# High weights first, and halved weight tiles: a change to the order in which TensorE consumes split weights

## The chip, the cores and the metric

The kernel runs on the 8 cores of one Trainium2 chip. Every core runs the same program on its own frames; no core waits for another inside the program. A time is the device time of the slowest core, in microseconds (us). The engines of a core are TensorE (PE; its weight loads PEld), VectorE (DVE), ScalarE (ACT), GpSimd (POOL) and SyncE (SP), which here issues every DMA.

## The reference

One step of a hybrid streaming layer, for 512 new frames with 16 learned frames ahead of them and for 8 running streams of 16 frames. All arrays are fp32, D_MODEL is 1024 and D_FF 4096.

```python
hin = rmsnorm(x, g_pre_mix);  z = hin @ w_in            # q, k, v, o, gates i and f, ca, cb, gm, gc
(C1, n1, m1), hm = mlstm_sequence(carry, (q, k, v, it, lf), n_lead)
branch_m = (headnorm(hm) * g_headnorm * sigmoid(o)) @ w_branch_m
u = ca * sigmoid(cb);  cv = silu(layernorm(depthwise_conv(u)))
branch_c = cv @ w_branch_c
merged = sigmoid(gm) * branch_m + sigmoid(gc) * branch_c
x = x + rmsnorm(merged @ w_out, g_post_mix)
hf = square(relu(rmsnorm(x, g_pre_ffn) @ w_ff1)) @ w_ff2
x = x + rmsnorm(hf, g_post_ffn)
```

## The kernel before, in words

**Units and tiles.** Each core computes 80 frames of its own (64 of the prompt, 16 of a running stream), and for the mLSTM state also keys and values of the earlier frames. The weights come in 38 units of two tiles each, in the order of the list `UNITS`: k with v, the convolution inputs, q, o and the gates (units 0 to 15), then the branch products `wc` (tiles 32 to 35) and `wm` (36 to 39), the output projection `wo` (40 to 43), the MLP's `f1` (44 to 59) and `f2` (60 to 75). A tile is 128 x 2048 fp32, 1 MiB: four blocks (index kk) of 128 rows by 512 columns. All cores read all tiles.

**The split.** TensorE multiplies in a format with a shortened mantissa (fp32r), so each fp32 operand is split into a high part, rounded to that format, and a low part, what is left. For a weight tile SP loads `RAW` (a ring of R = 7 slots); ACT writes the high part to `HI` (a ring of HR = 4; `hi`, L549); DVE writes the low part over the raw one (`LO` = `RAW` - `HI`, `lo`, L766). The inputs are split alike (`XPH` and `XPL`, `XOH` and `XOL`, `CVH`, `HMH`, `MH`, `HFH`, `FH` with their low parts). A product is three matmuls for each kk (`three`): input high by weight high, input low by weight high, input high by weight low. A tile so takes 12 matmuls of 512 columns on PE, all at L1113, which add up in one PSUM bank (`g`).

**Queues.** Each engine runs a list written out by hand. For each slot (a unit, or one chunk of frames of a `kv` unit) it does the steps `PRE[slot]`, then its part of the unit's product, then the steps `TAGS[slot]`. ACT and DVE split tiles one to two units ahead of PE. `load(n)` on SP waits until tile n - 7 is used up, and `hi(n)` on ACT until tile n - 4 is (semaphore `tile_done`). Steps named in the prediction: `tmg` (the merged branches are transposed on PE, which first needs DVE's product `GM` at L1089; ACT and DVE then split the result into `MH` and `ML`, L888, for `wo`); the sums of squares of a finished half of the `f2` result (`sums_of`: `QT` on ACT, L578, then `Z` on DVE, L1102, named WK in the rows); FS (L1107), the squared ReLU of an `f1` unit.

**Pieces.** `PIECES[n]` says in how many column ranges tile n is loaded and split: 4 for tiles 0 and 1, 2 for the last two, otherwise 1. Each range has its own DMA, ACT instruction and DVE instruction. PE waits on `w_lo` only, the count of low ranges done, since a low range follows its high one.

Of the kernel before, what the change touches and what calls it, by code (L numbers as in the profile page):

```python
# [27 lines left out]
KT = D // P  # L28
# [13 lines left out]
OWN = LP + LB  # L42
# [3 lines left out]
CL = P  # L46
# [21 lines left out]
NT = 2 * NU  # L68
AT = {x: i for i, x in enumerate(UNITS)}
KH = KT // 2  # L70
# [2 lines left out]
R = 7  # L73
HR = 4

PIECES = [4 if n < 2 else 2 if n >= NT - 2 else 1 for n in range(NT)]


SLOTS = [(i, c) for i, (kind, _) in enumerate(UNITS) for c in range(PC + 2 if kind == "kv" else 1)]
# [12 lines left out]
TAGS = {s: [] for s in range(len(SLOTS))}  # L92
# [84 lines left out]
def build(nc):  # L177
# [34 lines left out]
    XPH, at_xph = sb_at("XPH", [P, PC, KT, CL], R32)  # L212
# [97 lines left out]
    def sem(name):  # L310
        if name not in S:
            S[name] = nc.alloc_semaphore(name)
        return S[name]
# [26 lines left out]
    def gbank(use):  # L340
        return G[G_AT[use] % 2]
# [23 lines left out]
    def pieces_to(n):  # L365

        return sum(PIECES[0:n + 1])

# [25 lines left out]
    def sums_of(kind, j):  # L394

        if kind == "wo":
            return [(x, ("wo", x, 0), 2 * AT["wo", 1] + x + 1) for x in range(2)] if j else []
        return [(j // 4, ("f2", j, 0), 2 * AT["f2", j] + 2)] if kind == "f2" and j % 4 == 3 else []
# [31 lines left out]
    with nc.Block() as block:  # L430
# [327 lines left out]
        def _(dve):  # L758
# [297 lines left out]
            for s, (i, c) in enumerate(SLOTS):  # L1056
                kind, j = UNITS[i]
                use = (kind, j, c)
                parts(PRE[s])
                if kind == "kv" and c == S_REM:  # L1060

                    g_gone(dve, use)
                    if j:
                        V.inc(tt(ktok[0:REM, PC, :], ktok[0:REM, PC, :], QT[0:REM, 0:DH], ALU.add))
                        V.link(stt(vws[0:REM, PC, 0:DH], QT[0:REM, DH:WN], colv[0:REM, PC, j:j + 1], vws[0:REM, PC, 0:DH],
                                   ALU.mult, ALU.add))
                    else:
                        V.link(tt(KV[0:REM, PC, 0:WN], KV[0:REM, PC, 0:WN], QT[0:REM, :], ALU.add))
                    dve.sem_inc(sem("rem"), 1)
                elif kind == "cab":  # L1070
                    dve.wait_ge(sem("sb"), j + 1)
                    if j:
                        t_there(dve, ("tu", j - 1, 0))
                    g_read(stt(UT[:, 0:DH], gbank(use)[0:OB, 0:DH], rs110, SB[:, 0:DH], ALU.mult, ALU.mult), use)
                    g_gone(dve, use)
                    dve.sem_inc(sem("ut"), 1)
                elif kind == "wc":
                    done(dve, i)
                    g_gone(dve, ("gc", 1, 0))
                    if j == 0:  # L1080
                        t_there(dve, ("lnback", 0, 1))
                    g_read(tt(MG[:, half(j)], gbank(use)[0:OWN, :], GC[:, half(j)], ALU.mult), use)
                elif kind == "wm":
                    done(dve, i)
                    g_gone(dve, ("gm", 1, 0))
                    for x in range(2):
                        g_gone(dve, ("wc", x, 0))

                    g_read(tt(GM[:, half(j)], gbank(use)[0:OWN, :], GM[:, half(j)], ALU.mult), use)  # L1089
                    g_gone(dve, use)  # L1090
                    dve.sem_inc(sem("mg"), 1)
                for half_, result, tiles in sums_of(kind, j):
                    dve.wait_ge(sem("gpm_in" if kind == "wo" else "gpf_in"), 16)
                    gain = GPM if kind == "wo" else GPF
                    if kind == "wo":

                        dve.wait_ge(sem("cvh"), 2)

                    dve.wait_ge(sem("zsq"), (2 if kind == "f2" else 0) + half_ + 1)
                    if half_:  # L1100
                        row_mean_square(*((13, 4) if kind == "wo" else (30, 10)), "zvar")
                    g_read(tt(Z[:, half(half_)], gbank(result)[0:OWN, :], gain[:, half(half_)], ALU.mult), result)  # L1102
                if kind == "f1":
                    g_gone(dve, use)
                    if j:
                        t_there(dve, ("tf", j - 1, 0))
                    tt(FS[:, :], FR[:, :], FR[:, :], ALU.mult).then_inc(sem("f_sq"), 1)  # L1107
                parts(TAGS[s])

        @block.tensor  # L1110
        def _(pe):
            def mm(o, w, x, start=True, stop=True):
                return pe.matmul(o, w, x, start=start, stop=stop)  # L1113
# [2 lines left out]
                n = i.shape[0]  # L1116
                return pe.transpose(o, i, ident[0:n, 0:n])  # L1117

            def weights(n, x=0):
                pe.wait_ge(sem("w_lo"), pieces_to(n) - PIECES[n] + x + 1)  # L1120
                return (w.rearrange("p (k e) -> p k e", k=KH) for w in (HI[:, n % HR, :], LO[:, n % R, :]))

            def three(o, xh, xl, wh, wlo, start, stop):

                mm(o, xh, wh, start, False)
                mm(o, xl, wh, False, False)
                return mm(o, xh, wlo, False, stop)

            def product(i, use, xh, xl, first=True, last=True, counted=True, between=None):

                bank = G[G_AT[use] % 2][0:xh.shape[2], :]
                if first:

                    wait(pe, f"g_read{G_AT[use] % 2}", G_AT[use] // 2)
                for x in range(2):
                    wh, wlo = weights(2 * i + x)
                    for kk in range(KH):
                        if PIECES[2 * i + x] == 2 and kk == KH // 2:
                            weights(2 * i + x, 1)
                        ins = three(bank, xh[:, KH * x + kk, :], xl[:, KH * x + kk, :], wh[:, kk, :], wlo[:, kk, :],  # L1140
                                    first and x == kk == 0, last and x == 1 and kk == KH - 1)
                    if counted:
                        ins.then_inc(sem("tile_done"), 1)
                    if x == 0 and between:
                        between()
                return ins

            def first_chunks(x, between):

                for c in range(2):  # L1150

                    pe.wait_ge(sem("xl"), chunk_parts(c, x))
                    wh, wlo = weights(x)
                    for kk in range(KH):
                        if c == 0 and kk and kk * PIECES[x] % KH == 0:
                            weights(x, kk * PIECES[x] // KH)
                        k = KH * x + kk
                        ins = three(gbank(("kv", 0, c))[0:CL, :], XPH[:, c, k, :], XPL[:, c, k, :], wh[:, kk, :], wlo[:, kk, :],
                                    k == 0, k == KT - 1)
                    if x == 1:  # L1160
                        ins.then_inc(sem("t_kv"), 1)
                    if c == 0:
                        between()

            def rest_product(i, use, between):

                bank = gbank(use)
                wait(pe, f"g_read{G_AT[use] % 2}", G_AT[use] // 2)
                for x in range(2):
                    wh, wlo = weights(2 * i + x)  # L1170
                    for kk in range(KH):
                        k = KH * x + kk
                        both = (bank[0:2 * REM, :], XR[:, k, :], wh[:, kk, :], k == 0, k == KT - 1)
                        high = (bank[0:REM, :], XR[:, k, R_HI], wlo[:, kk, :], False, False)

                        for args in (both, high) if k < KT - 1 else (high, both):
                            ins = mm(*args)
                    if x == 0:
                        between()
                ins.then_inc(sem("t_kv"), 1)  # L1180

            def halves(i, kind, j, xh, xl, between):

                for x in range(2):
                    use = (kind, x, 0)
                    if j == 0:

                        wait(pe, f"g_read{G_AT[use] % 2}", G_AT[use] // 2)
                    wh, wlo = weights(2 * i + x)
                    for kk in range(KH):  # L1190
                        k = KH * j + kk
                        ins = three(gbank(use)[0:OWN, :], xh[:, k, :], xl[:, k, :], wh[:, kk, :], wlo[:, kk, :],
                                    j == kk == 0, j == 1 and kk == KH - 1)
                    ins.then_inc(sem("tile_done"), 1)
                    if x == 0:
                        between()
# [171 lines left out]
            for s, (i, c) in enumerate(SLOTS):  # L1368
                kind, j = UNITS[i]
# [145 lines left out]
```

## Time and profile before

| | |
|---|---|
| median of 3 runs | 382.88 us (381.77 to 400.42) |
| the profiled execution: its own time, and its span | 381.14 us, 379.6 us (core 3, the slowest) |
| spans of the 8 cores | 377.8 to 379.6 us |
| PE busy | 365.7 us, 96% |
| DVE busy | 289.8 us, 76% |
| ACT busy | 245.7 us, 65% |
| DMA | 87.64 MB, 231 GB/s over the span |

The span runs from the first to the last instruction of a core; the execution's own time is 1.5 us more. Rows of the trace give a start in us from the span's start, a duration, the engine, the line, the operation with output and inputs and their shapes, a count, and in brackets the idle time of the engine before it with what ended that. Matmuls overlap, so that their pace is read from start to start: here 0.23 us for 512 columns.

### The profile page before, as it was taken

The numbers are of one execution on the slowest core, as the hardware profiler recorded it, in microseconds if no ns is written. First come the engines' busy times: TensorE is split into PE (matmuls) and PEld (weight loads), VectorE is DVE, ScalarE is ACT, GpSimd is POOL, SyncE is SP. The second block draws the span as 40 slices with busy tenths as digits, with TensorE's granted clock in tenths as the row PEclk, the third lists the DMA queues.
The fourth block names the chain that finished last, engine by engine and source line by source line (L and its number), as shares of the span: only waits on it lengthen the run. The fifth ranks groups of instructions, "written<-read, shape, count | busy, mean of one in ns | idle before, by whom it ended". The sixth has DMA issues, their size and how long they took to land.

```text
span 379.6 us, 5444 instructions; the slowest of 8 cores (377.8 to 379.6 us)
## 1 busy us (share of the span) xinstructions
PE 365.7 (96%) x1710; PEld 254.1 (67%) x1710; DVE 289.8 (76%) x318; ACT 245.7 (65%) x363; POOL 12.0 (3%) x19
## 2 busy tenths in 40 slices
PE   8999999999999999999999989999999999999793
PEld 6767776676668676777767765666666666666461
DVE  3859969975949970699359786999689998977862
ACT  2539567799419556796194759755668778765640
POOL 0030010000000000000000000000020000000000
PEclk9999999999999999999999999999999999999897
DMA  6999778999840097009994785999959999999941
GB/s 125 333 323 304 255 262 262 319 306 285 279 137 0 7 274 219 2 2 146 56 246 148 226 257 182 293 315 332 335 205 274 323 329 342 336 347 335 314 168 35
DMA packets 18611, 87.64 MB, mean 231 GB/s; under 512 B 5000, under 2 KB 5512, under 8 KB 9240
## 3 DMA queue, kind: packets, MB, share of 16 engines
q1 hardware_dynamic: 18584, 87.31, 76.0%
q8 instruction: 14, 0.23, 0.2%
q14 instruction: 13, 0.11, 0.1%
HBM read 84.62 MB, written 2.68 MB: 230 GB/s over the span
## 4 chain that ended last, share of the span: by engine, by line
PE 77%; DVE 7%; DMA 6%; issue 4%; ACT 3%; POOL 1%; SPq 1%; DVEq 0%; POOLq 0%; ACTq 0%
PE g L1113 64%; PE pair L1113 9%; DMA RAW<-wts 3%; DVE LO L766 3%; DMA WK<-xp 2%; PE t L1117 2%; PE t L1113 1%; DVE SS L787 1%; DVE XPL L781 1%; DVE XPR L773 1%; ACT WK L549 1%; ACT XPH L549 1%; POOL XOR L519 1%; ACT HI L549 1%; SPq L442 0%
## 5 line engine op out<-in xcount | busy, mean ns | idle before, releaser
L766 DVE TENSOR_TENSOR LO<-RAW,HI 128x2048 fp32r<-128x2048 f32 (+2 forms) x84 | 172.8, 2082 | 13.4 <-ACT HI L549 11.3
L549 ACT ACTIVATE HI<-RAW 128x2048 fp32r<-128x2048 f32 (+2 forms) x84 | 145.8, 1750 | 32.6 <-DMA RAW<-wts 20.9
L1113 PE MATMUL g<-HI,XOH 128*80 128x512 f32 (+2 forms) x128 | 51.9, 405 | 0.0
L1113 PE MATMUL g<-HI,XOL 128*80 128x512 f32 (+2 forms) x128 | 50.4, 394 | 0.0
L1113 PE MATMUL g<-LO,XOH 128*80 128x512 f32 (+2 forms) x128 | 50.3, 393 | 0.0
L1113 PE MATMUL g<-HI,XPH 128*128 128x512 f32 x96 | 39.9, 415 | 1.3 <-DVE LO L766 1.2
L1113 PE MATMUL g<-LO,XPH 128*128 128x512 f32 x96 | 37.9, 395 | 0.0
L1113 PE MATMUL g<-HI,XPL 128*128 128x512 f32 x96 | 37.9, 394 | 0.0
L646 ACT ACTIVATE WK<-U,cst_sb 128x64 f32<-128x64 f32 x124 | 31.1, 408 | 2.8 <-DVE CV L1001 2.8
L1113 PE MATMUL g<-HI,FH 128*80 128x512 f32 x64 | 26.1, 408 | 2.2 <-DVE LO L766 2.2
L1113 PEld LDWEIGHTS g<-LO,XOH 128*80 128x80 f32 (+2 forms) x128 | 21.0, 164 | 8.7
L1113 PEld LDWEIGHTS g<-HI,XOH 128*80 128x80 f32 (+2 forms) x128 | 21.0, 164 | 7.8
L1113 PEld LDWEIGHTS g<-HI,XOL 128*80 128x80 f32 (+2 forms) x128 | 21.0, 164 | 7.7
L1113 PE MATMUL g<-HI,FL 128*80 128x512 f32 x64 | 25.7, 402 | 0.0
L1113 PE MATMUL g<-LO,FH 128*80 128x512 f32 x64 | 25.4, 398 | 0.0
L1113 PE MATMUL g<-HI,HFH 128*80 128x512 f32 x64 | 25.3, 396 | 0.0
L1113 PE MATMUL g<-HI,HFL 128*80 128x512 f32 x64 | 25.0, 391 | 0.0
L1113 PE MATMUL g<-LO,HFH 128*80 128x512 f32 x64 | 25.0, 391 | 0.0
L1113 PEld LDWEIGHTS g<-HI,XPH 128*128 128x128 f32 x96 | 18.1, 188 | 7.8 <-issue 3.9
L705 ACT ACTIVATE KV<-g 128x256 f32<-128x256 f32 (+2 forms) x15 | 5.7, 381 | 26.3 <-PE g L1113 26.3
L1001 DVE TENSOR_REDUCE CV<-WK 128x80 f32<-128x2480 f32 x8 | 21.9, 2736 | 0.8
L1113 PEld LDWEIGHTS g<-LO,XPH 128*128 128x128 f32 x96 | 18.0, 188 | 4.2
(235 smaller groups left out, 517.9 us busy)
## 6 DMA issues: line engine op xcount, KB each, us to landing
RAW<-wts SPq DMA_DIRECT2D x72, 1024.0 KB, 8.7
RAW<-wts SPq DMA_DIRECT2D x8, 256.0 KB, 7.6
RAW<-wts SPq DMA_DIRECT2D x4, 512.0 KB, 13.4
CTD<-ctd SPq DMA_DIRECT2D x1, 1028.0 KB, 26.5
ctp_o<-CTP SPq DMA_DIRECT2D x4, 257.0 KB
ctd_o<-CTD SPq DMA_DIRECT2D x4, 257.0 KB
WK<-xp SPq DMA_DIRECT2D x4, 256.0 KB, 7.7
WK<-xo SPq DMA_DIRECT2D x1, 632.0 KB, 11.6
```

The lines of the kernel that those rows point to most:

```text
L519: g.tensor_tensor(o, raw, bc_k(vec("g_pre_mix"), KT, m), ALU.mult).then_inc(sem("xg_rest"), 1)
L549: act.activation(o, i, fn, **kw).then_inc(sem(name), 1)
L646: ins = act.activation(prod[1][:, 0:LP, w], U[:, h, w:w + LP], ACT.Copy, scale=cw[:, h, w:w + 1])
L705: act.activation(ktok[rs_, c_, :], bank[rs_, 0:DH], ACT.Copy)
L766: tt(LO[:, s, c], RAW[:, s, c], HI[:, n % HR, c].bitcast(F32), ALU.subtract).then_inc(sem("w_lo"), 1)
L773: tt(XPR[:, c, ks], raw_p[:, c, ks], bc_k(vec("g_pre_mix", ks.start, n), n, CL), ALU.mult).then_inc(sem("xg"), 1)
L781: tt(lo_, v, hi_.bitcast(F32), ALU.subtract).then_inc(sem("xl"), 1)
L787: dve.tensor_reduce(SS[:, o], x.rearrange("p k t -> p t k"), AX.X, ALU.add).then_inc(sem("ss"), 1)
L1001: dve.tensor_reduce(CV[:, h, :], prod[h % 2], AX.X, ALU.add).then_inc(sem("cv"), 1)
L1113: return pe.matmul(o, w, x, start=start, stop=stop)
L1117: return pe.transpose(o, i, ident[0:n, 0:n])
```

## The change

First, PE takes each tile in two passes: for all four kk the two matmuls with the high weight, then for all four the one with the low weight. It waits on `w_hi` ahead of the first pass and on `w_lo` ahead of the second. Second, from tile 32 on (`wc`) each tile is loaded and split in two halves of 1024 columns. Third, at unit `f2` 3 DVE does its `TAGS` (the low part of tile 70, the first of `f2` 5) ahead of the sum `Z`, not behind it.

```diff
-PIECES = [4 if n < 2 else 2 if n >= NT - 2 else 1 for n in range(NT)]
+PIECES = [4 if n < 2 else 2 if n >= 2 * AT["wc", 0] else 1 for n in range(NT)]
...
+                if kind == "f2" and j == 3:
+                    parts(TAGS[s])
                 for half_, result, tiles in sums_of(kind, j):
...
-                parts(TAGS[s])
+                if kind != "f2" or j != 3:
+                    parts(TAGS[s])
...
-            def weights(n, x=0):
-                pe.wait_ge(sem("w_lo"), pieces_to(n) - PIECES[n] + x + 1)
+            def weights(n):
                 return (w.rearrange("p (k e) -> p k e", k=KH) for w in (HI[:, n % HR, :], LO[:, n % R, :]))
...
-            def three(o, xh, xl, wh, wlo, start, stop):
-                mm(o, xh, wh, start, False)
-                mm(o, xl, wh, False, False)
-                return mm(o, xh, wlo, False, stop)
+            def part_there(name, n, kk):
+                if kk * PIECES[n] % KH == 0:
+                    pe.wait_ge(sem(name), pieces_to(n) - PIECES[n] + kk * PIECES[n] // KH + 1)
+
+            def tile_products(n, o, xh, xl, start, stop):
+                wh, wlo = weights(n)
+                for kk in range(KH):
+                    part_there("w_hi", n, kk)
+                    mm(o, xh[:, kk, :], wh[:, kk, :], start and kk == 0, False)
+                    mm(o, xl[:, kk, :], wh[:, kk, :], False, False)
+                for kk in range(KH):
+                    part_there("w_lo", n, kk)
+                    ins = mm(o, xh[:, kk, :], wlo[:, kk, :], False, stop and kk == KH - 1)
+                return ins
```

`product`, `first_chunks` and `halves` call `tile_products` for each tile in place of their loops over `three`. `rest_product` (a few frames of the `kv` units) keeps its order and its wait.

On PE, the first tile of `wc` 0 stood before as follows (CVH and CVL are the input's parts, HI and LO the weight's; the semaphores waited for are in brackets):

```order
L1113 MATMUL g<-HI,CVH 80x512 [waits cvl,g_read0,w_lo]
L1113 MATMUL g<-HI,CVL 80x512
L1113 MATMUL g<-LO,CVH 80x512
L1113 MATMUL g<-HI,CVH 80x512
L1113 MATMUL g<-HI,CVL 80x512
L1113 MATMUL g<-LO,CVH 80x512
```

On PE, the same tile now (it is a halved one):

```order
L1117 MATMUL g<-HI,CVH 80x512 [waits cvl,g_read0,w_hi]
L1117 MATMUL g<-HI,CVL 80x512
L1117 MATMUL g<-HI,CVH 80x512
L1117 MATMUL g<-HI,CVL 80x512
L1117 MATMUL g<-HI,CVH 80x512 [waits w_hi]
L1117 MATMUL g<-HI,CVL 80x512
L1117 MATMUL g<-HI,CVH 80x512
L1117 MATMUL g<-HI,CVL 80x512
L1117 MATMUL g<-LO,CVH 80x512 [waits w_lo]
L1117 MATMUL g<-LO,CVH 80x512
L1117 MATMUL g<-LO,CVH 80x512 [waits w_lo]
L1117 MATMUL g<-LO,CVH 80x512
```

The four matmuls with the low weight moved behind the eight with the high one, and their waits with them.

On DVE, from `wc` 0 to the second `tmg`, the difference is this piece:

```order
 L1082 TENSOR_TENSOR WK<-g,GC 80x512
-L766 TENSOR_TENSOR LO<-RAW,HI 128x2048 x2
+L766 TENSOR_TENSOR LO<-RAW,HI 128x1024 x4
 L865 SCALAR_TENSOR_TENSOR HML<-t,cst_sb,HMH 128x80 x2
 L1082 TENSOR_TENSOR WK<-g,GC 80x512
-L766 TENSOR_TENSOR LO<-RAW,HI 128x2048 x2
+L766 TENSOR_TENSOR LO<-RAW,HI 128x1024 x4
 L1089 TENSOR_TENSOR GM<-g,GM 80x512
-L766 TENSOR_TENSOR LO<-RAW,HI 128x2048 x2
+L766 TENSOR_TENSOR LO<-RAW,HI 128x1024 x4
 L888 TENSOR_TENSOR ML<-t,MH 128x320
```

Nothing moved there; each low part became two instructions.

On DVE, around the sum of `f2` 3, this stood before:

```order
L891 TENSOR_TENSOR FL<-t,FH 128x320 [waits fh]
L766 TENSOR_TENSOR LO<-RAW,HI 128x2048 [waits w_hi] x5
L1102 TENSOR_TENSOR WK<-g,GPF 80x512 [waits gpf_in,zsq]
L766 TENSOR_TENSOR LO<-RAW,HI 128x2048 [waits w_hi] x4
L766 TENSOR_TENSOR LO<-RAW,HI 128x1024 [waits w_hi] x4
```

On DVE, at the same place now:

```order
L891 TENSOR_TENSOR FL<-t,FH 128x320 [waits fh]
L766 TENSOR_TENSOR LO<-RAW,HI 128x1024 [waits w_hi] x12
L1105 TENSOR_TENSOR WK<-g,GPF 80x512 [waits gpf_in,zsq]
L766 TENSOR_TENSOR LO<-RAW,HI 128x1024 [waits w_hi] x10
```

One tile's low part (tile 70) went from behind the sum to ahead of it: six tiles stand there where five stood.

## Rows read from the trace of the kernel before

**Rows 1.** The page, busy time of PE with share and instructions.
```profile
PE 365.7 (96%) x1710; PEld 254.1 (67%) x1710; DVE 289.8 (76%) x318; ACT 245.7 (65%) x363; POOL 12.0 (3%) x19
```

**Rows 2.** PE's waits on core 3: who for whom, us, times, longest.
```profile
PE g L1113 <- DVE LO L766: 3.5, 4, 2.2
```

**Rows 3.** PE's timeline at the start, core 3.
```profile
45.48 0.95 PE L1113 MATMUL pair<-ones,SS 128*128 128x1 f32 x8 [0.52 <-DVE SS L787]
```

**Rows 4.** PE's timeline from `f2` 4's end to its last matmul, core 3.
```profile
352.58 0.39 PE L1113 MATMUL g<-LO,FH 128*80 128x512 f32 x1
355.14 0.69 PE L1113 MATMUL g<-HI,FH 128*80 128x512 f32 x1 [2.17 <-DVE LO L766]
...
358.72 0.39 PE L1113 MATMUL g<-HI,FH 128*80 128x512 f32 x1
...
372.98 0.39 PE L1113 MATMUL g<-LO,FH 128*80 128x512 f32 x1
```

**Rows 5.** Busy time in a stretch of core 3; the third last is PE's clock.
```profile
356.00:359.00 3.00, 3.00 (x10) 1.82 (x9) 3.00 (x2) 1.81 (x2) 0.00 (x0) 0.61 0.92 238
```

**Rows 6.** ACT's timeline, then DVE's, ahead of that wait, core 3.
```profile
349.52 1.92 ACT L549 ACTIVATE HI<-RAW 128x2048 fp32r<-128x2048 f32 x1 [2.07 <-DMA RAW<-wts]
351.35 0.57 ACT L578 ACTIVATE QT<-g 80x512 f32<-80x512 f32 x1
...
352.11 0.69 DVE L1102 TENSOR_TENSOR WK<-g,GPF 80x512 f32<-80x512 f32 x1 [2.26 <-ACT QT L578]
352.72 6.74 DVE L766 TENSOR_TENSOR LO<-RAW,HI 128x2048 fp32r<-128x2048 f32 x3
```

**Rows 7.** Cores' spans; then the same wait on core 0 and on core 5.
```profile
core 3: 379.6 us, clock 0.990
...
core 5: 378.4 us, clock 0.997
...
355.22 0.43 PE L1113 MATMUL g<-HI,FH 128*80 128x512 f32 x1 [1.47 <-DVE LO L766]
...
355.40 0.43 PE L1113 MATMUL g<-HI,FH 128*80 128x512 f32 x1 [0.93 <-DVE LO L766]
```

**Rows 8.** DVE's groups by form: count, busy us, mean ns; idle before.
```profile
L766 DVE TENSOR_TENSOR LO<-RAW,HI 128x2048 fp32r<-128x2048 f32 x72 | 163.0, 2284 | 10.1 <-ACT HI L549 8.0 <-DVE UT L1074 0.8 <-DVE GM L1089 0.5
...
L766 DVE TENSOR_TENSOR LO<-RAW,HI 128x1024 fp32r<-128x1024 f32 x4 | 4.6, 1222 | 0.0
```

**Rows 9.** DVE's timeline, two whole tiles; then one whole tile and four halves.
```profile
243.61 4.48 DVE L766 TENSOR_TENSOR LO<-RAW,HI 128x2048 fp32r<-128x2048 f32 x2
...
360.27 6.84 DVE L766 TENSOR_TENSOR LO<-RAW,HI 128x2048 fp32r<-128x2048 f32 x5 [0.81 <-ACT HI L549]
```

**Rows 10.** DVE's timeline from `gc` 1 to `wo` 0, core 3.
```profile
234.88 4.52 DVE L766 TENSOR_TENSOR LO<-RAW,HI 128x2048 fp32r<-128x2048 f32 x2 [0.26 <-DVE sm L975]
...
253.44 0.68 DVE L1089 TENSOR_TENSOR GM<-g,GM 80x512 f32<-80x512 f32 x1
...
258.79 0.48 DVE L888 TENSOR_TENSOR ML<-t,MH 128x320 fp32r<-128x320 f32 x1
```

**Rows 11.** PE's timeline in `wc` 0, `wm` 1 and `wo` 0, core 3.
```profile
237.34 0.43 PE L1113 MATMUL g<-HI,CVH 128*80 128x512 f32 x1 [0.20 <-DVE LO L766]
...
254.17 0.40 PE L1113 MATMUL g<-LO,HMH 128*80 128x512 f32 x1
254.59 0.42 PE L1113 MATMUL t<-cst_sb,WK 80*128 80x80 f32 x2
...
259.64 0.43 PE L1113 MATMUL g<-HI,MH 128*80 128x512 f32 x1 [0.30 <-DVE ML L888]
```

**Rows 12.** Busy time in two stretches, as rows 5; the last two are DMA.
```profile
363.00:365.00 2.00, 2.00 (x11) 1.26 (x10) 2.00 (x3) 1.44 (x2) 0.00 (x0) 1.00 1.00 389
300.00:320.00 20.00, 20.00 (x100) 13.28 (x99) 19.02 (x14) 15.33 (x14) 0.00 (x0) 1.00 1.00 338
```

**Rows 13.** ACT's timeline, the last half tile, core 3.
```profile
364.62 1.06 ACT L549 ACTIVATE HI<-RAW 128x1024 fp32r<-128x1024 f32 x1 [0.16 <-DMA RAW<-wts]
```

More of the change, by code:

```diff
@@ L1135, in product @@
                 for x in range(2):
[L1136 to L1141, printed above, removed]
+                    ks = slice(KH * x, KH * x + KH)
+                    ins = tile_products(2 * i + x, bank, xh[:, ks, :], xl[:, ks, :], first and x == 0, last and x == 1)
                     if counted:
@@ L1152, in first_chunks @@
                     pe.wait_ge(sem("xl"), chunk_parts(c, x))
[L1153 to L1159, printed above, removed]
+                    ks = slice(KH * x, KH * x + KH)
+                    ins = tile_products(x, gbank(("kv", 0, c))[0:CL, :], XPH[:, c, ks, :], XPL[:, c, ks, :], x == 0, x == 1)
                     if x == 1:
@@ L1169, in rest_product @@
                 for x in range(2):
+                    pe.wait_ge(sem("w_lo"), pieces_to(2 * i + x))
                     wh, wlo = weights(2 * i + x)
@@ L1188, in halves @@
                         wait(pe, f"g_read{G_AT[use] % 2}", G_AT[use] // 2)
[L1189 to L1193, printed above, removed]
+                    ks = slice(KH * j, KH * j + KH)
+                    ins = tile_products(2 * i + x, gbank(use)[0:OWN, :], xh[:, ks, :], xl[:, ks, :], j == 0, j == 1)
                     ins.then_inc(sem("tile_done"), 1)
```

## The prediction

> **What bounds the kernel now.** I read the page first: PE is busy 365.7 of 379.6 us [rows 1], so whatever helps must shorten what PE waits for, or its clock. The list of PE's waits comes next: all that the split of weights costs it is 3.5 us, in four waits, the longest 2.2 us [rows 2]. Then I went along PE's timeline and looked for starts more than 0.23 us apart. After 46 us there are few such places. Three have to do with this change: 0.20 us at 237, two small ones at 254 and 260 [rows 11], and the long one at 355 [rows 4]. In the last stretch the DMA engines are full (share 1.00 at 338 GB/s from 300 to 320 us [rows 12]), so landings set a second bound there, close behind PE.
>
> **The long wait.** On core 3 the last matmul of `f2` 4 starts at 352.58 and the first of `f2` 5 at 355.14 [rows 4]: 2.56 us where 0.23 is the pace, 2.3 lost. Then PE does 9 matmul starts in the 3.58 us up to 358.72, where the pace makes it 2.07: 1.5 us more, because the granted clock has dropped (0.61 of full speed in the mean of 356 to 359 [rows 5], that is, the 1.2 GHz level for part of it). The cause stands on ACT and DVE [rows 6]: the high part of tile 70 starts at 349.52, when its DMA has landed; ACT's sum, queued behind it, starts at 351.35; DVE's sum at 352.11, after 2.26 us of idling; and the low part of tile 70, queued behind that, only at 352.72. It ends at 355.0, and PE starts.
>
> Other cores lose less there and keep their clock: 1.47 us on core 0, 0.93 on core 5 [rows 7], plus about 0.16 of start-up that the idle time doesn't count. So the 379.6 us of core 3 hold 3.8 us of this, core 5's 378.4 us about 1.1.
>
> **The change part by part.**
>
> *Two passes, and the moved sum, at 355.* PE now asks for the high part of tile 70 first. That is done at 351.44 (349.52 + 1.92 [rows 6]), and PE comes at 352.81 (352.58 + 0.23): no wait. The low part is asked for eight matmuls later, at 352.81 + 8 x 0.23 = 354.65. With the sum out of the way DVE starts it at 351.5 and ends at 353.8. So the wait goes, and with it the drop of the clock: 3.8 us on core 3, 1.6 on core 0, 1.1 on core 5. Either edit alone would nearly do: with the two passes but the old place of the sum, the low part at 355.0 would be 0.35 us late. The sum itself, now 2.3 us later on DVE, is needed only after the last matmul, 20 us on.
>
> *What is late next.* Landings. The last half tile reaches ACT at 364.62 [rows 13]; its high part takes 1.06 us, and behind that PE has at least four high and four low matmuls to do, 1.84 us: 367.5. PE's own work from 352.81 is 72 matmuls, 16.6 us: it would end at 369.4 on core 3. So PE stays the bound by some 1.5 to 2 us, and the full gain at 355 reaches the end.
>
> *Two passes elsewhere.* The 0.20 us at 237 (low part of tile 33 [rows 11]) goes as well, 0.35 from start to start. At the start of the program PE's two waits for quarter tiles shrink, but PE stops at 45.48 for a sum of squares on DVE [rows 3], whose chain the change leaves as it was; what PE saves ahead of it adds to that wait. I count 0 for it, bounds 0 and -0.3. The number of matmuls, their shapes and so PE's 0.23 us stay; the added waits cost nothing either, by the last two tiles, which are halved and so have two waits each already: from 358.72 to 372.98 there are 62 starts, 0.230 us apart [rows 4].
>
> *Halves on DVE.* 42 tiles get a second instruction. One tile of 2048 takes 2.284 us, a half 1.222 [rows 8]: 0.16 us more for a tile if each is paid in full. But they overlap: two whole tiles take 4.48 us, so the second starts 2.20 us after the first; and one whole tile with four halves takes 6.84 us, so a half starts (6.84 - 2.20 - 1.22) / 3 = 1.14 us after the one before it [rows 9]. Two halves then cost 2.28, 0.08 us more than a whole tile. I take 0.08, with 0.16 as the other end; as the five ran on without a gap, 0.08 is the nearer row.
>
> The Trainium skill speaks against halving here: VectorE: DVE Perf Modes, section "The TRN2 errata — SBUF-src ops pay a fixed extra latency per instruction", says that many small tiles pay that latency once for each tile. Its formula for a `tensor_tensor` of N elements, (N + 151) / 0.96 ns, gives 2291 and 1224 ns, as the rows do, and so 0.16 us for each tile by this page. By the row on five instructions half of that is hidden behind the neighbour.
>
> *Where that lands.* From 234.88 to 259.27 DVE goes through nine whole tiles with no idle time but fixed hand-overs, and at its end PE waits for it twice [rows 10, 11]. The product `GM` starts at 253.44, behind seven of the tiles; PE is free for `tmg` at 254.40 and starts at 254.59. `ML` ends at 259.27, behind all nine, and PE starts `wo` at 259.64. So DVE's extra time is PE's here: 7 x 0.08 = 0.56 us at `GM`, 9 x 0.08 = 0.72 in all by `ML`. The 0.35 us saved at 237 only let PE arrive earlier at a wait that DVE sets. From 260 on PE is 0.7 us later than before (1.4 by the other end). Behind it, ahead of the MLP, DVE has slack again: in `f1` it is busy 19.02 us of 20 [rows 12], and two more overlaps of 0.08 for each unit of 5.8 us make that 19.6. PE has no wait there now, and with the later need for low parts it has 1.84 us more room.
>
> *Halves on ACT and in the DMA.* ACT is busy 65% of the span [rows 1], a half can start while the other is still coming, and tile 70's high part is done 1.4 us before PE wants it: 0. SP issues 42 more DMAs, but where landings count the DMA engines have work queued and don't wait for an issue: 0. The rate of half tiles: from 363 to 365 only halves are under way, at 389 GB/s against 338 of whole tiles [rows 12]. So I count 0 for the transfer too.
>
> **Sum.** Core 3: 379.6 - 3.8 + 0.7 = 376.5. Core 5, which has least to win: 378.4 - 1.1 + 0.7 = 378.0, now the slowest; core 0 falls by 0.9. The slowest core goes from 379.6 to 378.0, so 1.6 us. The profiled execution took 381.14 us, 1.7 below the median of the runs; carried over, 382.88 - 1.6 gives 381.3. The lowest run shown is 1.1 below the median, so that the median itself may stand 1 us off.
>
> **The rivals.**
>
> *Halves cost DVE nothing that counts.* If the hand-over were hidden wholly, core 5 would end at 377.3 and the gain would be 2.3 us: 380.6. For it: the overlap of rows 9 already hides half. Against: the stretch before 260 has no idle time in which the rest could vanish.
>
> *Each instruction pays in full.* With 0.16 us a tile, `ML` is 1.4 us late, and in `f1` DVE needs 19.02 + 0.32 x 3.4 = 20.1 us of 20, so it becomes the bound there for another 0.3 us. Core 5 ends at 378.4 - 1.1 + 1.4 + 0.3 = 379.0: 0.6 us less than before, 382.3. For it: both mean durations. Against: the starts.
>
> *Half tiles move more slowly.* The DMA engines are full at 300 us [rows 12] and the last half lands at 364.6 [rows 13]: 21 tiles of 3.1 us. PE's lead over the landings is about 1.5 us; if a tile takes 0.07 us (2.3%) longer than now, landings become the bound, and at 0.15 us (4.8%) all the gain is gone. At 10% it is 21 x 0.31 = 6.5 us, less the lead of 1.5 and the gain of 1.6: 3.4 us slower than before, 386.3. For it: each tile has twice as many rows to move, of 4 KiB instead of 8. Against: 389 GB/s in rows 12, though of a short stretch, in which other cores are also near their end.
>
> The Trainium skill, DMA: Bandwidth & Descriptors, section "Rules for kernel authors", asks for 1 MiB or more in a DMA for the best rate, which a half tile falls short of. By that page this rival is the likely one; the row of halves speaks for the other side.
>
> **Chances.** The forecast 0.55 (381.3, with its own range 380 to 382), free halves 0.15 (380.6), full price 0.17 (382.3), slower transfers 0.08 (over 382.9, at 10% 386.3), something else 0.05. Leaving out the far part of the last two, and with 1 us either way for the median, the range is 378.8 to 384.8. A measurement of this kernel tells about 2% (7.7 us) from no change: faster would be below 375.2, for which no case here is enough; slower above 390.5, which only the far end of slower transfers reaches. So 0.02, 0.94 and 0.04.
>
> **What the profile of the changed kernel would show.** PE's wait for `LO` at `f2` 5 is gone on every core and no core has a clock below 1.00 after 350 us; if a wait of over 0.3 us stands there, the order of DVE was read wrongly. `tmg` and `wo` 0 start later by 0.5 and 0.7 us than before, with PE waiting for `GM` and `ML`; if they don't, halves are free. Pairs of halves on DVE start 2.28 us apart. The DMA rate from 300 us on stays near 338 GB/s; if it is under 331, landings bind, and PE waits for `HI` instead. I would be wrong above all if a new wait for `HI` appears in `f2`, or if another engine's queue, ACT's above all, falls behind with its doubled instructions.

## The result, and the profile after

The changed kernel takes 395.36 us in the median of 7 runs (388.92 to 411.84), the kernel before 382.88 on the same chip. The forecast was 381.3, at most 384.8: it is wrong, and on the other side of no change. Of the seven runs two (405.71 and 411.84) have a die at a lower clock, three (395.08 to 395.55) lie 1.6% or more above the quickest with no core's clock below 0.98, and only 391.09 and 388.92 us are compared with the runs of before. Their ratio is 1.0224, with a 95% interval from 1.0184 to 1.0264. So the change costs at least some 2.2%, or 8.5 us of 381.

The profiled execution took 391.09 us. The spans of the cores, 377.8 to 379.6 us before, now lie 9.7 us apart (the list of cores, the quickest and the slowest; core 5 took 378.4 before [rows 7]):

```profile
core 1: 379.8 us, clock 0.994
...
core 5: 389.5 us, clock 0.992
```

On the page PE has its 1710 matmuls as before and is busy 367.8 us against 365.7 [rows 1]; the span is 9.9 us longer than that of [rows 7]'s core 3. The DMA engines move the same bytes at 225 GB/s in place of 231, and a half tile takes 12.6 us from its issue to its landing, a whole one 9.0:

```profile
span 389.5 us, 5924 instructions; the slowest of 8 cores (379.8 to 389.5 us)
...
PE 367.8 (94%) x1710; PEld 252.9 (65%) x1710; DVE 293.9 (75%) x360; ACT 252.0 (65%) x405; POOL 10.9 (3%) x19
...
DMA packets 24662, 87.68 MB, mean 225 GB/s; under 512 B 5672, under 2 KB 6184, under 8 KB 20664
...
RAW<-wts SPq DMA_DIRECT2D x88, 512.0 KB, 12.6
RAW<-wts SPq DMA_DIRECT2D x30, 1024.0 KB, 9.0
```

The list of PE's waits on core 5 (engine and line, whom it waited for: us, times, longest) answers to [rows 2]. The waits for `LO` are down to 0.3 us; in their place stand waits for `HI` (2.6 of the 4.2 us in `f2`, the rest at the start of the program), for the squared ReLU FS, and for the sums WK behind `wo`:

```profile
PE g L1117 <- ACT HI L549: 4.2, 8, 1.4
PE t L1121 <- DVE FS L1110: 2.9, 3, 1.1
PE t L1121 <- DVE WK L1012: 2.6, 2, 2.4
...
PE g L1117 <- DVE HML L865: 0.7, 1, 0.7
...
PE g L1117 <- DVE ML L888: 0.4, 1, 0.4
PE g L1117 <- DVE LO L766: 0.3, 1, 0.3
```

**Where the time went.** Core 5 of both kernels, by the start of the first matmul of each product on PE's timeline, us:

| | `wc` 0 | `wo` 0 | `f1` 0 | `f2` 0 | end of last matmul | span |
|---|---|---|---|---|---|---|
| before | 235.60 | 261.01 | 280.08 | 326.09 | 372.17 | 378.4 |
| after | 235.36 | 261.37 | 283.57 | 333.30 | 383.31 | 389.5 |

Up to `wo` 0 the branch products take 0.60 us more than before (26.01 against 25.41), near the 0.7 that was forecast for DVE. Then `wo` takes 3.1 us more, `f1` 3.7 and `f2` 3.9.

**What changed there** is seen in stretches of core 5 (busy time of each engine, then PE's clock, the DMA engines' share and GB/s). Before, from 240 to 277 us, then after from 240, 300 and 320 on; [rows 12] have 338 for 300 to 320 before:

```profile
240.00:277.00 37.00, 36.66 (x178) 24.15 (x176) 32.60 (x30) 23.00 (x20) 0.54 (x1) 1.00 0.99 324
```

```profile
240.00:277.00 37.00, 35.62 (x175) 23.76 (x173) 31.06 (x36) 23.75 (x29) 0.00 (x0) 1.00 1.00 277
...
300.00:320.00 20.00, 20.00 (x99) 13.13 (x98) 17.85 (x21) 13.55 (x17) 0.00 (x0) 1.00 0.99 268
320.00:345.00 25.00, 22.06 (x101) 13.78 (x100) 19.17 (x21) 16.50 (x20) 0.00 (x0) 1.00 0.99 315
```

The engines that move the data are as full as before (0.99 to 1.00), but in the same time they move 14.5% less: 277 GB/s against 324. All 8 cores show it from 240 to 277: 275 to 290 after, 317 to 331 before. From 300 to 320 three cores are still slow (268 to 289), the others have 314 to 325, and from 320 on all have 315 to 347, where before they had 338 to 346.

**How late landings reach PE.** At the end of `wo`, on ACT, then DVE, then PE (start, duration, and in brackets the idle time and what ended it):

```profile
273.06 1.06 ACT L549 ACTIVATE HI<-RAW 128x1024 fp32r<-128x1024 f32 x1 [2.11 <-DMA RAW<-wts]
275.02 1.06 ACT L549 ACTIVATE HI<-RAW 128x1024 fp32r<-128x1024 f32 x1 [0.90 <-DMA RAW<-wts]
275.98 0.58 ACT L578 ACTIVATE QT<-g 80x512 f32<-80x512 f32 x1
...
276.75 0.69 DVE L1105 TENSOR_TENSOR WK<-g,GPM 80x512 f32<-80x512 f32 x1 [4.29 <-ACT QT L578]
...
275.35 1.99 PE L1117 MATMUL t<-QD 128*128 128x256 f32 x8
279.73 0.47 PE L1121 MATMUL t<-cst_sb,WK 80*128 80x80 f32 x4 [2.39 <-DVE WK L1012]
```

The tile that lands late is of `f1`, and PE doesn't want it yet. But ACT's list has its high part ahead of the sum of the finished `wo` result; the sum waits, DVE's next step waits for the sum, and PE has nothing to do for 2.4 us. It is the pattern of [rows 6], now at another place. The other cores wait there 0.4 to 3.7 us.

The wait has a second price, as at 355 in the kernel before [rows 5]: behind it core 5's granted clock is 0.50 of full speed, the 1.2 GHz level, for over 3 us (PE's clock is the third last number):

```profile
281.00:284.00 3.00, 3.00 (x9) 2.29 (x8) 2.33 (x6) 3.00 (x6) 0.50 (x1) 0.50 0.86 339
```

So it is on cores 0, 2, 4 and 6, which waited 2.2 to 3.7 us; cores 1, 3 and 7 keep their clock, though core 7 waited 2.6. From the first of these transposes to the first matmul of `f1` the three cores take 2.97 us each, the five 3.38 to 4.01. On core 4 `f1` itself then takes 47.4 us against 46.3 on the three, without a wait for FS. By this the clock costs about 1 to 1.8 us on each of the five, an estimate from these times.

On core 5 the pattern comes three times more, twice in `f1` and once at the beginning of `f2`, with FR on ACT behind a late half, and FS behind that (on the other cores PE waits 0.3 us at most for FS):

```profile
322.94 1.06 ACT L549 ACTIVATE HI<-RAW 128x1024 fp32r<-128x1024 f32 x1 [0.20 <-DMA RAW<-wts]
323.90 0.67 ACT L754 ACTIVATE FR<-g,st 80x512 f32<-80x512 f32 x1
...
324.74 0.69 DVE L1110 TENSOR_TENSOR FS<-FR 80x512 f32<-80x512 f32 x1 [2.91 <-ACT FR L754]
...
325.72 0.47 PE L1121 MATMUL t<-cst_sb,FS 80*128 80x80 f32 x4 [1.11 <-DVE FS L1110]
```

In `f2`, where the lead is used up, PE waits for `HI` itself, six times from 0.15 to 0.85 us, 2.6 in all; the first and the last long one:

```profile
357.81 0.43 PE L1117 MATMUL g<-HI,FH 128*80 128x512 f32 x1 [0.85 <-ACT HI L549]
...
371.68 0.43 PE L1117 MATMUL g<-HI,FH 128*80 128x512 f32 x1 [0.78 <-ACT HI L549]
```

### The profile page after: what moved, and what is told of

Its sections match the earlier page's. It is cut to its first block, busy times and chain, and to the rows that moved or that the text cites. A ratio compares the mean times of both kernels' runs of the same rounds, so it can differ in the third digit from the quotient of the medians.

```text
span 389.5 us, 5924 instructions; the slowest of 8 cores (379.8 to 389.5 us)
## 1 busy us (share of the span) xinstructions
PE 367.8 (94%) x1710; PEld 252.9 (65%) x1710; DVE 293.9 (75%) x360; ACT 252.0 (65%) x405; POOL 10.9 (3%) x19
## 4 chain that ended last, share of the span: by engine, by line
PE 64%; DMA 15%; DVE 6%; issue 5%; ACT 5%; SPq 2%; POOL 1%; DVEq 0%; ACTq 0%; POOLq 0%
PE g L1117 53%; DMA RAW<-wts 13%; PE pair L1117 9%; DMA WK<-xp 2%; DVE LO L766 2%; ACT HI L549 2%; PE t L1121 1%; SPq L442 1%; DVE SS L787 1%; SPq L446 1%; ACT WK L549 1%; POOL XOR L519 1%; PE t L1117 1%; ACT QT L578 1%; DVE XPR L773 0%
## 5 line engine op out<-in xcount | busy, mean ns | idle before, releaser
L766 DVE TENSOR_TENSOR LO<-RAW,HI 128x1024 fp32r<-128x1024 f32 (+2 forms) x126 | 177.2, 1439 | 13.7 <-ACT HI L549 11.2
L549 ACT ACTIVATE HI<-RAW 128x1024 fp32r<-128x1024 f32 (+2 forms) x126 | 152.4, 1235 | 42.5 <-DMA RAW<-wts 32.1
L1117 PE MATMUL g<-LO,XOH 128*80 128x512 f32 (+2 forms) x128 | 34.8, 393 | 0.0
L1117 PE MATMUL g<-LO,XPH 128*128 128x512 f32 x96 | 26.7, 396 | 0.4 <-DVE LO L766 0.3
L1117 PEld LDWEIGHTS g<-HI,XPL 128*128 128x128 f32 x96 | 18.1, 189 | 3.6
L1117 PE MATMUL g<-LO,FH 128*80 128x512 f32 x64 | 17.4, 393 | 0.0
## 6 DMA issues: line engine op xcount, KB each, us to landing
RAW<-wts SPq DMA_DIRECT2D x88, 512.0 KB, 12.6
WK<-xo SPq DMA_DIRECT2D x1, 632.0 KB, 12.6
```

The source lines that it names most:

```text
L549: act.activation(o, i, fn, **kw).then_inc(sem(name), 1)
L766: tt(LO[:, s, c], RAW[:, s, c], HI[:, n % HR, c].bitcast(F32), ALU.subtract).then_inc(sem("w_lo"), 1)
```

## The experiments

All ratios are to the kernel before, run beside them on the same chip, with their 95% intervals. "Rate" is of all 8 cores from 240 to 277 us, GB/s; "landing" is the median from issue to landing of a half tile (of a whole one where loads are not halved). In "halves in `f2`" the tiles of that stretch are still whole.

| run | DMAs per tile, rows, pitch | split in halves | ratio | spans | rate | landing |
|---|---|---|---|---|---|---|
| before | 1, 8 KiB, 8 KiB | no | 1 | 377.8 to 379.6 | 317 to 331 | 8.7 |
| after | 2, 4 KiB, 8 KiB | yes | 1.0224 | 379.8 to 389.5 | 275 to 290 | 12.6 |
| whole tiles | 1, 8 KiB, 8 KiB | no | 0.9962 [0.9942, 0.9982] | 375.5 to 379.6 | 318 to 331 | 8.6 |
| halved splits | 1, 8 KiB, 8 KiB | yes | 0.9961 [0.9930, 0.9991] | 376.4 to 378.2 | 317 to 328 | 8.7 |
| halved loads | 2, 4 KiB, 8 KiB | no | 1.0331 [1.0279, 1.0383] | 379.5 to 389.6 | 278 to 295, one core 320 | 12.9 |
| halves apart | 2, 4 KiB, 4 KiB | yes | 0.9978 [0.9963, 0.9993] | 376.5 to 378.3 | 304 to 315 | 9.0 |
| halves by partitions | 2, 8 KiB, 8 KiB | no | 1.1345 [1.1314, 1.1377] | 408.8 to 431.7 | 220 to 226 | 21.4 |
| pitch 12 KiB | 2, 4 KiB, 12 KiB | yes | 0.9935 [0.9914, 0.9957] | 376.3 to 377.9 | 305 to 316 | 8.7 |
| pitch 8.5 KiB | 2, 4 KiB, 8.5 KiB | yes | 1.0009 [0.9988, 1.0030] | 377.7 to 379.9 | 303 to 318 | 9.9 |
| passes alone | 1, 8 KiB, 8 KiB | no | 0.9968 [0.9944, 0.9993] | 375.9 to 379.9 | 313 to 331 | 8.7 |
| moved sum alone | 1, 8 KiB, 8 KiB | no | 0.9991 [0.9971, 1.0010] | 377.0 to 379.5 | 316 to 333 | 9.3 |
| halves in `f2` | 2 from tile 60, 4 KiB, 8 KiB | from 60 | 1.0088 [1.0054, 1.0121] | 377.0 to 382.6 | 325 to 334 | 15.9 |

The first four ran together and ask which half of "halves" costs the time, the DMA's or the engines'.

**Whole tiles.** The two passes and the moved sum, no more halves than before.

```diff
-PIECES = [4 if n < 2 else 2 if n >= 2 * AT["wc", 0] else 1 for n in range(NT)]
+PIECES = [4 if n < 2 else 2 if n >= NT - 2 else 1 for n in range(NT)]
```

> The two passes and the moved sum, with no tile halved beyond the last two, as before. Theory A (the transfers of half rows cost the time): the loss is gone, the wait of 0.9 to 2.2 us at f2 5 too, and the slowest core gains 2.3 us: about 380, ratio 0.990 to 0.997, DMA rate from 300 to 320 us back at 338 GB/s. Theory B (ACT and DVE pay for twice as many instructions): the same time, as these are gone too. Theory C (the two passes or the moved sum themselves cost time): stays near the changed kernel, 389 to 391, ratio about 1.02.

Measured 378.99 us, 0.9962. Without the halves the change is a gain. Core 5 from 240 to 277:

```profile
240.00:277.00 37.00, 35.91 (x180) 24.02 (x178) 32.48 (x28) 22.26 (x21) 0.54 (x1) 1.00 1.01 331
```

**Halved splits.** One DMA for a tile; ACT and DVE split it in halves.

```diff
+LOADS = [4 if n < 2 else 2 if n >= NT - 2 else 1 for n in range(NT)]
...
-                for x in range(PIECES[n]):
+                for x in range(LOADS[n]):
...
```

> As the changed kernel, but each tile from 32 on is loaded by one DMA of 1 MiB; ACT and DVE still split it in two halves. Theory A (transfers of half rows): fast, about 381, ratio 0.993 to 1.000, because only the 0.6 to 0.7 us of DVE's doubled instructions ahead of wo 0 are left; rate 338 GB/s from 300 to 320 us. Theory B (instructions): as slow as the changed kernel, ratio about 1.02.

Measured 379.4 us, 0.9961: the added instructions are not the cause.

**Halved loads.** The reverse: two DMAs, ACT and DVE split the tile whole (`PIECES` as before, `LOADS` as the changed `PIECES`).

> The other way round: each tile from 32 on comes by two DMAs of 128 rows of 4 KiB, and ACT and DVE split it whole when both are there. Theory A (transfers of half rows): as slow as the changed kernel or slower, 389 to 394, ratio 1.02 to 1.03, rate from 240 to 277 us near 278 GB/s where whole tiles have 325. Theory B (instructions): about 380, ratio 0.990 to 0.997.

Measured 393.77 us, 1.0331. The whole loss is in the loads. Whether a split that needs both halves adds to it can't be told: the runs lie between 391.18 and 396.16 us, five of the changed kernel's between 388.92 and 395.55. One core, 2, kept 320 GB/s from 240 to 277 us, and its `wo` and `f1` took 19.05 and 46.34 us as with whole tiles; the other seven had 278 to 295. Core 5:

```profile
240.00:277.00 37.00, 35.17 (x176) 23.39 (x175) 32.08 (x27) 21.82 (x20) 0.54 (x1) 1.00 1.00 291
```

**Halves apart.** As the changed kernel, but the two halves of a tile lie one behind the other in memory, so that each DMA reads 512 KB without gaps; they are in an array of their own, `wth`. Number, size and row length of the DMAs are those of the changed kernel.

```diff
-sp.dma_start(RAW[:, n % R, a:b], wts[n, :, a:b])...
+sp.dma_start(RAW[:, n % R, a:b], wts[n, :, a:b] if n < NH else wth[n - NH, x])...
```

> As the changed kernel, but the halved tiles lie in memory half by half, so that each DMA reads 512 KiB in one piece; before, its rows of 4 KiB lay 8 KiB apart. Theory A1 (it is the gaps between the rows): the rate is back at 325 to 338 GB/s, 380 to 382, ratio 0.993 to 1.000. Theory A2 (it is the shorter row or the smaller DMA): still slow, 388 to 392, ratio about 1.02, rate from 240 to 277 us near 278 GB/s.

Measured 380.14 us, 0.9978. So neither 4 KiB rows, nor 512 KB in a DMA, nor twice as many DMAs cost the time: what costs it is where the rows lie. A little of the rate stays away (304 to 315 GB/s where whole tiles have 318 to 331, and 320 to 329 from 320 to 345 us where they have 341 to 347), which this kernel's time doesn't show. Core 5:

```profile
240.00:277.00 37.00, 35.38 (x174) 23.39 (x172) 32.87 (x38) 23.32 (x31) 0.54 (x1) 1.00 1.00 314
```

The next runs ask what about the place it is: the gaps as such, or the pitch.

**Pitch of 12 KiB.** As the changed kernel, with the halved tiles in `wth` and 4 KiB behind each row that are never read.

```diff
-    wts, wif = din("wts", (NT, P, TW)), ...
+    wts, wth, wif = din("wts", (NH, P, TW)), din("wth", (NT - NH, P, TW + 1024)), ...
```

> The changed kernel with one thing different: from tile 32 on a row of a tile takes 12 KiB of memory in place of 8, of which the last 4 KiB are never read. Each half tile is read as 128 rows of 4 KiB, 12 KiB apart. If gaps as such cost the time, or that each region of memory is opened twice, it stays at the changed kernel's ratio, 1.02 to 1.03, with 275 to 290 GB/s from 240 to 277 us. If it is the pitch of 8 KiB, by which all rows of a half fall on the same part of the memory's channels, a pitch of 12 KiB spreads them: ratio 0.995 to 1.003 and 305 GB/s or more.

Measured 379.58 us, 0.9935. The gaps are wider than in the changed kernel, the rows of a tile are still read in two halves, and the loss is gone. So it isn't the gaps as such; the pitch of 8 KiB is what is left of them. Core 5:

```profile
240.00:277.00 37.00, 35.61 (x175) 23.66 (x173) 32.90 (x40) 23.61 (x30) 0.54 (x1) 1.00 0.99 307
```

**Pitch of 8.5 KiB.** The same with 512 bytes (`TW + 128`).

> As the run with a pitch of 12 KiB, but with 512 bytes behind each row: a pitch of 8.5 KiB. If gaps as such cost the time: 1.02 to 1.03, 275 to 290 GB/s from 240 to 277 us. If it is the alignment of the pitch: between the changed kernel and 0.997, nearer to the lower end the finer the memory is interleaved; over 300 GB/s if 512 bytes are enough to spread the rows, no change if the interleaving is coarser than 4 KiB.

Measured 381.64 us, 1.0009: 512 bytes bring back the rate of this stretch, too, and nearly all of the time. Core 5:

```profile
240.00:277.00 37.00, 35.61 (x174) 23.51 (x172) 32.92 (x41) 23.39 (x31) 0.54 (x1) 1.00 0.99 311
```

What is left against 12 KiB is in `f2`, which takes 46.2 to 46.9 us on the 8 cores, there 44.6 to 45.0. PE waits for `HI` in it, 1.2 us on the slowest core, 3 (1.6 us more stand at the start of the program, where the run with 12 KiB has up to 1.7):

```profile
359.45 0.43 PE L1118 MATMUL g<-HI,FH 128*80 128x512 f32 x1 [0.54 <-ACT HI L550]
...
362.13 0.43 PE L1118 MATMUL g<-HI,FH 128*80 128x512 f32 x1 [0.64 <-ACT HI L550]
```

Two things besides the pitch differ between these runs and the slow ones. All three that lost nothing or little have the halved tiles in `wth`, and none has them there at a pitch of 8 KiB; the changed kernel has them in one array with the whole tiles. And the pitches of 12 and 8.5 KiB ran on another chip than "halved loads" and "halves apart", and halves at 8 KiB did not run on it. That the place of the rows in memory costs the time is shown, since "halves apart" and "halved loads" ran side by side; that of the place it is the pitch is the likeliest reading, with the array as a rival that was not tried.

**Halves by partitions.** Each tile in two DMAs of 64 partitions, 8 KiB rows, no gaps; split whole.

```diff
+r = slice(x * P // 2, (x + 1) * P // 2)
+sp.dma_start(RAW[r, n % R, :], wts[n, r, :])...
...
```

> Each tile from 32 on comes in two DMAs of 512 KB, but halved by partitions: 64 rows of 8 KiB each, one block of memory without gaps; ACT and DVE split it whole. If the gaps between the 4 KiB rows cost the time (what the four runs before point to), this is like whole tiles: ratio 0.995 to 1.000, and 315 GB/s or more from 240 to 277 us. If two DMAs for a tile cost it, or a DMA of half the size, it stands at 1.02 to 1.03 with 280 to 290 GB/s there. A third way: a DMA of 64 partitions reaches only half of the ports into SBUF at a time, and the rate falls for that reason, to below 300 GB/s; then the ratio is above 1.01 although no gap is there.

Measured 433.35 us, 1.1345. This is the outcome of the third way of the expectation, far beyond the bounds that it gave (below 300 GB/s, a ratio above 1.01); the ports that it gives as the reason are shown by no run. Core 5:

```profile
240.00:277.00 37.00, 32.65 (x151) 21.25 (x150) 26.53 (x20) 17.11 (x13) 0.00 (x0) 0.95 1.02 225
```

The DMA engines are full and move 225 GB/s. Against "halves apart", with blocks of the same size and as free of gaps, what differs is that a DMA writes 64 partitions in rows of 8 KiB and not 128 in rows of 4 KiB; 8 KiB rows into 128 partitions ran at 317 to 331. That it is the partitions is argued from this, not tried by itself.

The last three go back to the other edits, and to how long the loss lasts.

**Passes alone.** "Whole tiles" with DVE's sum at its old place:

```diff
-                if kind == "f2" and j == 3:
-                    parts(TAGS[s])
...
-                if kind != "f2" or j != 3:
-                    parts(TAGS[s])
+                parts(TAGS[s])
```

> The two passes alone: whole tiles from 32 on, DVE's sum at its old place. If the order of the matmuls is what removes the stall at the first tile of f2 5, PE waits for the low part there 0.2 to 0.5 us in place of 1 to 2.3, and the ratio is 0.995 to 0.999, as with the moved sum. If the moved sum does it, the wait stays at 1 us or more on some core and the ratio is 0.999 to 1.001.

Measured 380.13 us, 0.9968. On cores 4, 5 and 6 PE waits 0.39 to 0.58 us for the low part at `f2` 5, on the others not at all. On core 6, DVE's low part behind the sum, then PE's second pass:

```profile
354.13 4.48 DVE L766 TENSOR_TENSOR LO<-RAW,HI 128x2048 fp32r<-128x2048 f32 x2
...
356.55 1.12 PE L1113 MATMUL g<-LO,FH 128*80 128x512 f32 x4 [0.58 <-DVE LO L766]
```

**The moved sum alone.** The reverse of this edit in the kernel before, and nothing else.

```diff
+                if kind == "f2" and j == 3:
+                    parts(TAGS[s])
                 for half_, result, tiles in sums_of(kind, j):
...
-                parts(TAGS[s])
+                if kind != "f2" or j != 3:
+                    parts(TAGS[s])
```

> The moved sum alone: tiles and matmul order as before, only DVE's low part of tile 70 ahead of the sum at f2 3. By the prediction's working either edit alone nearly removes the stall: here the low part is there 1.92 + about 2.3 us after the high part starts, some 1.2 us earlier than before, so that a core that waited 2.3 us waits about 1, and one that waited 0.9 not at all. Ratio 0.996 to 0.999. If the order of the matmuls is what counts, the wait stays above 1 us on several cores and the ratio is 0.999 to 1.001.

Measured 380.37 us, 0.9991, with 1 inside the interval: no gain that can be told. The long wait is split into several, on no core longer than 0.67 us; on core 5, where `f2` takes 47.33 us (before 46.08):

```profile
352.11 0.43 PE L1116 MATMUL g<-HI,FH 128*80 128x512 f32 x1 [0.40 <-DVE LO L766]
...
361.17 0.43 PE L1116 MATMUL g<-HI,FH 128*80 128x512 f32 x1 [0.51 <-DVE LO L766]
...
364.74 0.43 PE L1116 MATMUL g<-HI,FH 128*80 128x512 f32 x1 [0.58 <-DVE LO L766]
```

**Halves in `f2`.** The changed kernel with its halves (8 KiB pitch) only from tile 60 on: is a stream of them always slow?

```diff
-PIECES = [4 if n < 2 else 2 if n >= 2 * AT["wc", 0] else 1 for n in range(NT)]
+PIECES = [4 if n < 2 else 2 if n >= 2 * AT["f2", 0] else 1 for n in range(NT)]
```

> The changed kernel with its halves (pitch 8 KiB) only from tile 60 on, the f2 tiles; tiles 32 to 59 whole. In the changed kernel the rate is low from 240 to 277 us but near the old one from 320 to 345. If a stream of such halves is always slow, f2 is now slow too: 275 to 295 GB/s from 320 to 345, some 0.5 us more for each of 14 tiles, and the ratio is 1.010 to 1.018. If halves are slow only while the cores run in step and each asks for the same part of a tile, the first few f2 tiles are slow and the cores then drift apart: 300 to 325 GB/s, ratio 1.000 to 1.010. If late tiles don't suffer at all: over 330 GB/s and 0.995 to 0.999, as with whole tiles.

Measured 384.08 us, 1.0088. Core 5, from 300 (whole tiles), 320 and 345 on (halves):

```profile
300.00:320.00 20.00, 20.00 (x97) 13.06 (x95) 18.44 (x15) 15.69 (x14) 0.00 (x0) 1.00 1.00 337
320.00:345.00 25.00, 25.00 (x119) 16.33 (x118) 21.08 (x21) 16.19 (x19) 0.00 (x0) 1.00 1.00 279
345.00:365.00 20.00, 16.62 (x69) 9.07 (x67) 12.85 (x12) 11.17 (x13) 0.00 (x0) 1.00 1.01 330
```

From 320 on four cores have 279 to 286 GB/s and the other four 302 to 330; from 345 on all have 325 to 340. So the halves are slow not always, but at the beginning of such a stream, wherever it stands: here in the stretch to 345 us and not on every core, in the changed kernel from 240 to 277 us on all and from 300 to 320 on three. The ratio is that of the expectation's middle case, in which the cores run in step and ask for the same part of a tile; the rate is that of its first case on four cores. That the cores' step is the reason is not shown, since nothing here put them out of step on purpose.

## Why the prediction was wrong

**The step that failed** is "So I count 0 for the transfer too". It carried the 389 GB/s of half tiles over two microseconds at the end of the kernel before [rows 12] to a stream of 42 tiles. The row is right, and late halves are again no slower than whole tiles: 325 to 340 GB/s from 345 us on in "halves in `f2`", 321 to 330 before. But at its beginning such a stream moves 277 GB/s on core 5 where whole tiles move 324. That is 3.79 us a tile in place of 3.24 (1,048,576 bytes by the rate), so that the ten tiles from 240 to 277 us lose 5.4 us, far more than the 1.5 us of lead that the prediction reckoned with.

**The rival that held** is "Half tiles move more slowly", with a chance of 0.08: the kernel is slower because the tiles come more slowly. Its size and its reason did not hold. It let a tile take 10% longer from 300 us on; it was 17% from 240 on (3.79 for 3.24 us), on three cores until 320. Whether landings begin to bind at 2.3%, as it reckoned, no run shows; the halves at pitches of 4 and 12 KiB came some per cent more slowly and cost no time that can be told. It let late landings reach PE only at the end, through `HI`; most of the loss came earlier, through the sums and FR that ACT's list has behind a late high part: 2.6 us of WK and 2.9 of FS, against 2.6 of `HI` in `f2`, on core 5. It had no term for the clock, which fell behind the wait for WK. And it gave the 4 KiB rows as the reason, which "halves apart" refutes.

By the page that the prediction cited, the Trainium skill's DMA: Bandwidth & Descriptors, section "Rules for kernel authors", this rival was the likely one. The outcome agrees; the size of a DMA, which that rule goes by, was not the reason: DMAs of 512 KB at pitches of 4 and 12 KiB gave 0.9978 and 0.9935, at 304 to 316 GB/s.

What the Trainium skill states on the same page in its section "Latency and other measured facts" is nearer: copies whose rows lie a large power of two apart lose rate (207 GB/s at 512 KiB, 164 at 2 MiB, 103 at 4 MiB), and 4 KiB more on the pitch of 4 MiB gave it back (214); rows that fall on the same memory channels are its inferred cause. Here 4 KiB more of pitch brought 307 GB/s on core 5 in place of 277, at a far smaller pitch. An estimate from these figures of the Trainium skill would still have put the loss at 8 KiB near 0, as it is only 207 of 214 at 512 KiB; measured were 14.5%, and the measurement decides. That the channels are the cause is shown by no run here.

**The stall at `f2` 5: right.** No core of the changed kernel waits for `LO` after 345 us. What it is worth shows in "whole tiles": from the first `f2` matmul to the end of the last it takes 44.63 us on core 3, 44.59 on core 0 and 44.60 on core 5, before 48.67, 46.35 and 46.08: 4.0, 1.8 and 1.5 us less, where 3.8, 1.6 and 1.1 stood. "Either edit alone would nearly do" holds for the passes; the low part came 0.4 to 0.6 us late on three cores, forecast 0.35. For the moved sum alone it did not hold: its waits grew shorter, but there were more of them, and no gain in time can be told.

**The two passes elsewhere: nearly.** From `wc` 0 to `wm` 0 core 5 takes 11.18 us after, 11.81 before, 0.63 less in place of 0.35, and this is given back by `wo` 0, where DVE sets the pace, as forecast. Not foreseen: `f1` takes 46.3 us in "whole tiles", 46.0 before.

**DVE's halves: right.** Pairs of halves last 2.35 us, four 4.62, where two whole tiles take 4.48 [rows 9]: 0.07 more per tile, forecast 0.08. On core 5's timeline:

```profile
242.07 2.35 DVE L766 TENSOR_TENSOR LO<-RAW,HI 128x1024 fp32r<-128x1024 f32 x2
...
244.94 4.62 DVE L766 TENSOR_TENSOR LO<-RAW,HI 128x1024 fp32r<-128x1024 f32 x4
```

From `wc` 0 to `wo` 0 "halved splits" takes 26.01 us on core 5 and "whole tiles" 25.39: 0.62, forecast 0.72. That is less than the ratios of the two runs can tell apart (0.9961 and 0.9962).

**The sum without the transfer** was 1.6 us less than before, a ratio of 0.996. That is what "halved splits" gave (0.9961, from 0.9930 to 0.9991), where the transfer is as before.

**The signs that were named.** The prediction said that under 331 GB/s from 300 us on landings bind and PE waits for `HI`, and that a new wait for `HI` in `f2` or an ACT queue that falls behind with its doubled instructions would make it wrong. All of these came, but ACT fell behind late landings and not by its doubled instructions, which "halved splits" has too.

**What beats both kernels.** The passes with the moved sum on whole tiles (0.9962), and the changed kernel at a pitch of 12 KiB (0.9935). Both gain less than 1% on the kernel before. Their intervals overlap, and they did not run side by side, so that which is the better stays open; "halved splits", "passes alone" and "halves apart" (0.9961, 0.9968, 0.9978) lie close to them.

## What to carry to other kernels

When a load is cut in pieces, ask where the rows of a piece lie, not only how long they are: here it helped to store the pieces apart, or to lengthen a pitch of 8 KiB, and halving by partitions was the worst choice. A rate read from a short stretch, at the end of a kernel above all, isn't the rate of a stream; take it from a stretch as long as the one that it is used for. Where an engine's list has a step of the critical chain behind one that waits for a landing, a lead of PE over the landings doesn't protect it.

## What the hardware showed that was not expected

- Rows of 4 KiB at a pitch of 8 KiB: 275 to 290 GB/s for each of 8 cores that read the same tiles (in "halved loads" 278 to 295 on seven and 320 on one); at 4 KiB, 12 KiB and 8.5 KiB 303 to 318, whole tiles 313 to 334. At 8 KiB the rate comes back, by 320 us where the halves began before 240, by 345 where they began with `f2`. Why it does is open.
- Tiles moved 64 partitions at a time: 220 to 226 GB/s with the DMA engines full, against 317 to 331 with 128 partitions and rows of the same length.
- A wait of 2.2 to 3.7 us at the end of `wo` is followed by a granted clock of 0.50 for some 3 us on five cores, while a core that waited 2.6 us kept 1.00.
